# LRU and S5 stages: GpSimd's low parts of a weight unit in four operations of 256 columns instead of one of 1024

## The chip, the cores and the metric

The kernel runs on one core of a Trainium2 chip. The core has a matrix engine (TensorE, PE in the profile, with its weight loads as PEld), a vector engine (VectorE, DVE), an engine for activation functions (ScalarE, ACT), a programmable engine (GpSimd, POOL) and a queue engine that issues DMAs (SyncE, SP). Each engine works through its own list of instructions in order; semaphores tie the lists together. The metric is the device time of one execution in microseconds. Before the change it is 2983.23 us, the median of 3 runs (2980.91 to 2985.93).

## What is computed

One layer of a hybrid backbone: an input modulated by adaLN goes through three recurrent branches (gated linear attention, S5, RG-LRU), which share one input projection; then come the branch projections, a gated merge, LayerNorm, and an MLP with another LayerNorm. A context of 128 tokens and 1024 latent tokens are worked on together (1152 columns). What matters here is that the columns of the input projection are computed branch by branch, all in float32:

```python
def mixer(h, lw, init):
    proj = h @ lw["w_in"]
    q, k, v, r, glr, u, lx, ly, gates = jnp.split(proj, _in_splits(), axis=-1)
    ...
    ys_f, sr_f, si_f = s5_scan(ug, ...)
    ...
    xc = centred_depthwise_conv(lx, lw["lru_conv_w"], lw["lru_conv_b"]).astype(F32)
    ga = jnp.einsum("btnc,encd->btend", xb, lw["lru_w_a"].astype(F32)) + lw["lru_b_a"]
    ...
    hf, lf = rglru_scan(xc, ga[:, :, 0], gi[:, :, 0], lam[0], lru0[:, 0])
    hb, lb = rglru_scan(_flip(xc), ...)
    y_lru = ((hf + _flip(hb)) * jax.nn.gelu(ly.astype(F32))).astype(dt)
    g_gla, g_s5, g_lru = jnp.split(jax.nn.sigmoid(gates), 3, axis=-1)
```

## The kernel before

The program has four stages, one after the other, with a barrier of all engines between them: `modulate_and_lru`, `gla`, `s5_and_gates` and `merge_and_mlp`. In all of them float32 products are made on TensorE from split operands: a float32 value is the sum of a high part that TensorE multiplies at full rate and of a low part (the value minus its high part), and a product is three matmuls, high x high, high x low and low x high.

The weights come in units of 128 partitions x 1024 columns (`UW`), which are eight 128 x 128 blocks. A unit gives 128 output columns for all 1152 tokens, in three bands of 384 (`NB`, `BW`); a band is 8 x 3 = 24 matmuls into one bank of PSUM. `Stream` keeps two buffers of each of raw unit, high part and low part. A unit's way is:

1. SyncE loads it into `w_raw` (`load`, L154), once the low part of the unit two before it is made (`split_done`).
2. In the LRU and S5 stages ScalarE copies it into `w_hi` (`split_hi`, L177), once the bands of the unit two before it are done.
3. GpSimd makes `w_lo = w_raw - w_hi` (`split_lo`, L182), once `hi_done` says so, and raises `split_done`.
4. TensorE waits for `split_done` ahead of the unit's first band (L391 in LRU, L1750 in S5), then runs its three bands.

`split_lo` is used in two stages only. The `gla` stage and `merge_and_mlp` make their low parts in lines of their own (L973, L169, L2551).

**LRU.** 12 blocks of 128 channels; block i has unit 2i for `lx` and unit 2i+1 for `ly`. TensorE's order is x bands of block i+1 between the gates of block i (L421 to L423), then the y bands of block i+1. VectorE does the convolution of block i+1 (L607, and three dependent operations of 1155 columns, L610), its low part `xc_lo` (L620, L621), and the scans of block i (L646) and the output `lru_y` (L656, L657). ScalarE evacuates the banks (L480), makes the sigmoids (L510), decays (L519) and high parts. GpSimd's list is the low parts of two units and then `lw_lo`, 128 x 512 (L368), for each block. At the end of the stage the first three units of `gla` (24 to 26) are split here too, and two of them multiplied; the last block's scans, `lru_y` and its store end the stage.

**S5.** 32 units: 8 for `u` and 24 for the gates. In its first 200 us VectorE builds tables and powers, one dependent operation after the other (up to L2165), then for each of 16 batches of groups the output weights `ca` (L2189 to L2194) and the states (L2204 to L2230). TensorE's bands are laid between the small products of the batches: the transposes of GpSimd's input weights (L1767), `inputs`, `lag_blocks` (L1794, which need `ca`) and `outputs`. GpSimd makes a batch's input weights (six operations of 512 columns, L1704 to L1709) in the same list as the low parts of the units.

Of the kernel before, what the change touches and what calls it, by code (L numbers as in the profile page):

```python
# [7 lines left out]
F32 = mybir.dt.float32  # L8
# [3 lines left out]
ALU = mybir.AluOpType  # L12
# [44 lines left out]
UW = 1024  # L57
# [71 lines left out]
class Stream:  # L129
# [49 lines left out]
    def split_lo(self, pool, u, par):  # L179

        pool.wait_ge(self.hi_done, u + 1)
        pool.tensor_tensor(self.lo[par][:], self.raw[par], self.hi[par][:].bitcast(F32),  # L182
                           ALU.subtract).then_inc(self.split_done, 1)

    def project(self, pe, u, par, q, rhi, rlo, set_=None, nk=KD, k0=0, wait_split=True, start=True, stop=True,
                free=None):
# [3069 lines left out]
```

## Time and profile before

| | us |
|---|---|
| median of 3 runs | 2983.23 |
| lowest and highest | 2980.91, 2985.93 |
| the profiled execution | 2990.47 |
| its span, first to last instruction | 2988.7 |
| TensorE busy in the span | 2812.8 (94%) |
| VectorE busy | 1819.2 (61%) |
| ScalarE busy | 1137.7 (38%) |
| GpSimd busy | 812.1 (27%) |
| the 57 low parts of L182 | 170.4 |

The stages stand in the span at 0 to 480 us (modulation, then LRU), 480 to 985 (GLA), 985 to 1560 (S5 and gates) and from there to the end (merge and MLP). A time in the trace is counted from the span's start. In a timeline row stand the start, the duration, engine, line, operation, output <- inputs and shapes, and in square brackets the time that the engine sat idle before it and what released it. Matmuls overlap, so the duration of one is longer than the distance to the next.

### The profile page before, as it was taken

Reading aid. Unit: us, or ns where it says so; the run is one execution under the profiler, and the core shown is the slowest. Engines: PE = TensorE matmul, PEld = TensorE weight load, DVE = VectorE, ACT = ScalarE, POOL = GpSimd, SP = SyncE. Lnnn points to the kernel's source line nnn. Section 1 sums busy time; section 2 is a strip of 40 time slices with the busy share of each in tenths; the row PEclk is TensorE's granted clock in tenths of the full one; section 3 lists DMA queues with packets and bytes.
Section 4 is the critical chain, followed back from the end, with each engine's and each line's share of the span. In section 5 each row is a group of like instructions: output and inputs, shape, how many; then the busy total and the mean of one; then the engine's idle time right before and its main releaser. Section 6 shows DMA issues by size and latency. Waiting matters only on the chain. (4 is left out here: it accounts for less than half of the span.)

```text
span 2988.7 us, 41328 instructions
## 1 busy us (share of the span) xinstructions
PE 2812.8 (94%) x16768; PEld 2747.4 (92%) x16768; DVE 1819.2 (61%) x2422; ACT 1137.7 (38%) x1709; POOL 812.1 (27%) x381
## 2 busy tenths in 40 slices
PE   6999997899999798999979999999999999999996
PEld 6999997789889798999979999999999999999996
DVE  7688885455444699999956546788642232223226
ACT  2798984343434323444433101003652112211224
POOL 0223321101110135555504344343111111111123
PEclk9999998999999899999989999999999999999998
DMA  5112111001110344444435446444111111111111
GB/s 225 54 52 67 62 48 60 29 24 50 49 33 25 100 154 164 121 121 121 121 111 178 169 142 206 143 133 165 36 36 43 43 43 43 43 43 43 43 42 65
DMA packets 111177, 257.78 MB, mean 86 GB/s; under 512 B 20960, under 2 KB 54752, under 8 KB 110752
## 3 DMA queue, kind: packets, MB, share of 16 engines
q1 hardware_dynamic: 100608, 214.19, 23.0%
q10 hardware_dynamic: 10400, 41.24, 3.8%
q8 instruction: 117, 1.92, 0.3%
q14 instruction: 52, 0.43, 0.0%
HBM read 199.01 MB, written 56.37 MB: 85 GB/s over the span
## 5 line engine op out<-in xcount | busy, mean ns | idle before, releaser
L2621 PE MATMUL bank<-yhi,w_hi 128*128 128x384 f32 x1560 | 525.6, 337 | 5.8 <-POOL w_lo L2551 3.5
L2621 PE MATMUL bank<-ylo,w_hi 128*128 128x384 f32 x1560 | 522.1, 335 | 0.0
L2621 PE MATMUL bank<-yhi,w_lo 128*128 128x384 f32 x1560 | 522.0, 335 | 0.0
L2551 POOL TENSOR_TENSOR w_lo<-w_raw,w_hi 128x1024 fp32r<-128x1024 f32 x69 | 169.3, 2454 | 681.7 <-ACT w_hi L2729 681.7
L182 POOL TENSOR_TENSOR w_lo<-w_raw,w_hi 128x1024 fp32r<-128x1024 f32 x57 | 170.4, 2990 | 605.7 <-ACT w_hi L177 605.5
L2588 PE MATMUL bank<-yhi,w_hi 128*128 128x384 f32 x864 | 291.1, 337 | 28.4 <-POOL w_lo L169 24.0
L2621 PEld LDWEIGHTS bank<-yhi,w_hi 128*128 128x128 f32 x1560 | 293.7, 188 | 9.9 <-POOL w_lo L2551 4.4
L2621 PEld LDWEIGHTS bank<-ylo,w_hi 128*128 128x128 f32 x1560 | 293.5, 188 | 1.2 <-issue 0.3
L2621 PEld LDWEIGHTS bank<-yhi,w_lo 128*128 128x128 f32 x1560 | 293.5, 188 | 0.0
L2588 PE MATMUL bank<-ylo,w_hi 128*128 128x384 f32 x864 | 289.8, 335 | 0.0
L2588 PE MATMUL bank<-yhi,w_lo 128*128 128x384 f32 x864 | 289.8, 335 | 0.0
L1750 PE MATMUL bank<-hhi,w_hi 128*128 128x384 f32 x768 | 266.1, 346 | 11.0 <-SPq L1568 8.2
L3040 DVE SCALAR_TENSOR_TENSOR x<-bank,mod,x 128x384 f32<-128x384 f32 (+2 forms) x256 | 126.1, 515 | 240.3 <-PE bank L2621 240.0
L1750 PE MATMUL bank<-hhi,w_lo 128*128 128x384 f32 x768 | 259.7, 338 | 0.0
L1750 PE MATMUL bank<-hlo,w_hi 128*128 128x384 f32 x768 | 259.2, 337 | 0.0
L3029 DVE TENSOR_TENSOR mrg_scr<-gt 128x384 f32<-128x384 f32 x96 | 53.6, 558 | 282.8 <-ACT yhi L2757 282.7
L391 PE MATMUL bank<-hhi,w_hi 128*128 128x384 f32 x624 | 210.9, 338 | 10.1 <-DVE hlo L696 10.1
L391 PE MATMUL bank<-hhi,w_lo 128*128 128x384 f32 x624 | 210.5, 337 | 0.0
L391 PE MATMUL bank<-hlo,w_hi 128*128 128x384 f32 x624 | 210.4, 337 | 0.0
L2729 ACT ACTIVATE w_hi<-w_raw 128x1024 fp32r<-128x1024 f32 x69 | 72.6, 1052 | 326.7 <-PE bank L2621 315.0
L2588 PEld LDWEIGHTS bank<-yhi,w_hi 128*128 128x128 f32 x864 | 163.1, 189 | 31.9 <-POOL w_lo L169 25.3
L1750 PEld LDWEIGHTS bank<-hhi,w_hi 128*128 128x128 f32 x768 | 146.1, 190 | 18.9 <-SPq L1568 9.2
(433 smaller groups left out, 6618.8 us busy)
## 6 DMA issues: line engine op xcount, KB each, us to landing
w_raw<-in_mlp_units SPq DMA_DIRECT2D x64, 512.0 KB, 3.6
w_raw<-in_s_units SPq DMA_DIRECT2D x32, 512.0 KB, 4.5
mrg_scr<-in_w_ada_rows SPq DMA_DIRECT2D x32, 512.0 KB, 3.7
mid_gates<-gate ACTq DMA_DIRECT2D x24, 576.0 KB, 3.3
gt<-mid_gates SPq DMA_DIRECT2D x24, 576.0 KB, 4.1
w_raw<-in_gla_units SPq DMA_DIRECT2D x25, 512.0 KB, 3.9
w_raw<-in_lru_units SPq DMA_DIRECT2D x24, 512.0 KB, 4.0
x<-in_x_t SPq DMA_DIRECT2D x16, 576.0 KB, 10.0
```

Of the source, the lines that this page charges most:

```text
L182: pool.tensor_tensor(self.lo[par][:], self.raw[par], self.hi[par][:].bitcast(F32), ALU.subtract).then_inc(self.split_done, 1)
L391: mm = pe.matmul(out, wts[u % 2][:, w], r[:, k, cols], start=(k == 0 and n == 0), stop=(k == KD - 1 and n == 2))
L1750: mm = pe.matmul(out, wts[par][:, w], r[:, k, cols], start=(k == 0 and x == 0), stop=(k == KD - 1 and x == 2))
L2551: pool.tensor_tensor(WLO[SLOT[u]], S.raw[u % 2], WHI[SLOT[u]].bitcast(F32), ALU.subtract).then_inc(S.split_done, 1)
L2588: mm = pe.matmul(out, wt[par][:, w], r[:, slot, cols], start=(k == 0 and n == 0), stop=(k == len(order) - 1 and n == 2))
L2621: mm = pe.matmul(out, wt[SLOT[u]][:, w], r[:, k, band_cols(b)], start=(k == first and y == 0), stop=(k == last and y == 2))
L2729: act.activation(WHI[SLOT[u]], S.raw[u % 2], ACT.Copy).then_inc(S.hi_done, 1)
L3029: st(dve.tensor_tensor(asq, r, r, ALU.mult))
L3040: ins = dve.scalar_tensor_tensor(x1[:, m, c0:c1], core.bank[n % 6][:, c0 - b * BW:c1 - b * BW], mod[:, 5 * KD + m, c:c + 1], x1[:, m, c0:c ...
```

## The change

`split_lo` issues four subtractions of 256 columns each, one after the other, where it issued one of 1024. The wait for the high part stays ahead of the first, and the semaphore `split_done` is raised by the last. So GpSimd's list has 57 x 4 = 228 operations in place of 57, 30 units of S5 and 27 of the LRU stage; the lists of the other engines are the same.

```diff
     def split_lo(self, pool, u, par):
 
         pool.wait_ge(self.hi_done, u + 1)
-        pool.tensor_tensor(self.lo[par][:], self.raw[par], self.hi[par][:].bitcast(F32),
-                           ALU.subtract).then_inc(self.split_done, 1)
+        for x in range(0, UW, UW // 4):
+            part = slice(x, x + UW // 4)
+            ins = pool.tensor_tensor(self.lo[par][:, part], self.raw[par][:, part], self.hi[par][:, part].bitcast(F32),
+                                     ALU.subtract)
+        ins.then_inc(self.split_done, 1)
```

## Rows read from the trace of the kernel before

**Rows 1.** Busy time by stretch: from:to, length, PE PEld DVE ACT POOL, PEclk, DMA share, GB/s.

```profile
65.00:445.00 380.00, 372.60 (x2113) 368.78 (x2112) 318.01 (x284) 329.47 (x455) 110.31 (x36) 0.99 0.18 56
...
985.00:1200.00 215.00, 195.65 (x1169) 191.67 (x1169) 191.08 (x285) 60.50 (x111) 79.50 (x41) 0.94 0.45 143
...
1200.00:1500.00 300.00, 300.00 (x2119) 288.82 (x2120) 287.20 (x290) 134.17 (x292) 151.25 (x88) 1.00 0.43 121
```

**Rows 2.** The changed line: count, ns min/median/max, and its waiters, of whom none is listed.

```profile
L182 POOL TENSOR_TENSOR w_lo<-w_raw,w_hi x57: 2363/2819/4243, 37.3 to 1509.9; 128x1024 fp32r<-128x1024 f32 x57
...
who waited for it (us, times):
```

**Rows 3.** Timeline of GpSimd, LRU stage.

```profile
71.22 1.29 POOL L368 TENSOR_TENSOR lw_lo<-lw_raw,lw_hi 128x512 fp32r<-128x512 f32 x1 [12.26 <-ACT lw_hi L467]
...
80.53 2.39 POOL L182 TENSOR_TENSOR w_lo<-w_raw,w_hi 128x1024 fp32r<-128x1024 f32 x1 [8.01 <-ACT w_hi L177]
...
129.37 4.23 POOL L182 TENSOR_TENSOR w_lo<-w_raw,w_hi 128x1024 fp32r<-128x1024 f32 x1 [13.56 <-ACT w_hi L177]
...
443.32 2.53 POOL L182 TENSOR_TENSOR w_lo<-w_raw,w_hi 128x1024 fp32r<-128x1024 f32 x1 [12.76 <-ACT w_hi L177]
```

**Rows 4.** Timeline of VectorE, LRU stage.

```profile
80.53 6.52 DVE L610 SCALAR_TENSOR_TENSOR xc<-lx,lru_params,xc 128x1155 f32<-128x1155 f32 x3
...
102.23 0.29 DVE L627 TENSOR_TENSOR it<-it,xc 128x128 f32<-128x128 f32 x1 [7.25 <-ACT it L510]
...
129.07 2.32 DVE L646 TENSOR_TENSOR_SCAN ht<-at,lru_params,it 128x1024 f32<-128x1024 f32 x1
...
131.67 3.15 DVE L656 TENSOR_TENSOR lru_y<-ht 128x1152 f32<-128x1152 f32 x1
...
146.39 1.26 DVE L627 TENSOR_TENSOR it<-it,xc 128x128 f32<-128x128 f32 x1
...
443.57 4.43 DVE L646 TENSOR_TENSOR_SCAN ht<-at,lru_params,it 128x1024 f32<-128x1024 f32 x1
...
450.03 1.36 DVE L657 TENSOR_TENSOR lru_y<-lru_y,ly 128x1152 f32<-128x1152 f32 x1
...
468.03 2.51 DVE L646 TENSOR_TENSOR_SCAN ht<-at,it 128x128 f32<-128x128 f32 x1
```

**Rows 5.** Timeline of TensorE, LRU stage and its end.

```profile
83.06 0.41 PE L391 MATMUL bank<-hhi,w_hi 128*128 128x384 f32 x1
...
90.02 0.41 PE L421 MATMUL bank<-xc_hi,lw_hi 128*128 128x384 f32 x1 [2.55 <-DVE xc_lo L621]
...
93.30 0.69 PE L421 MATMUL bank<-xc_hi,lw_hi 128*128 128x384 f32 x1 [1.24 <-ACT rt L510]
...
140.20 0.34 PE L391 MATMUL bank<-hhi,w_hi 128*128 128x384 f32 x1
...
481.75 0.66 PE L988 MATMUL bank<-hhi,w_hi 128*128 128x384 f32 x1 [10.12 <-ACT glr L1099]
```

**Rows 6.** Timeline of ScalarE, LRU stage's last block.

```profile
451.46 1.28 ACT L519 ACT_TABLE_LOAD   x1 [1.84 <-DVE lru_y L657]
```

**Rows 7.** Busy time by stretch, start of LRU; PEclk is the number after POOL's.

```profile
94.80:98.20 3.40, 3.40 (x12) 3.40 (x11) 0.19 (x3) 1.39 (x2) 1.93 (x1) 0.50 0.03 7
```

**Rows 8.** Timeline of TensorE, S5 setup.

```profile
1144.86 0.33 PE L1767 MATMUL bank<-s_ident,wtr 128*128 128x128 f32 x1 [2.38 <-POOLq L1710]
...
1156.98 0.64 PE L1794 MATMUL bank<-ca0r,bblk0r 128*32 128x128 f32 x2 [5.27 <-DVEq L2195]
...
1182.86 0.41 PE L1794 MATMUL bank<-ca1r,bblk1r 128*32 128x128 f32 x2 [2.51 <-DVEq L2195]
```

**Rows 9.** Timeline of GpSimd, S5 setup: first and last of twelve subtractions.

```profile
1012.51 2.58 POOL L182 TENSOR_TENSOR w_lo<-w_raw,w_hi 128x1024 fp32r<-128x1024 f32 x1 [20.79 <-ACT w_hi L177]
...
1170.36 2.92 POOL L182 TENSOR_TENSOR w_lo<-w_raw,w_hi 128x1024 fp32r<-128x1024 f32 x1 [6.80 <-ACT w_hi L177]
```

**Rows 10.** Timeline of VectorE, S5 setup, beside the first of them.

```profile
1012.75 2.63 DVE L2069 TENSOR_TENSOR pwi<-pwi,ptmp 128x256 f32<-128x256 f32 x1
```

## The prediction

> **What bounds the kernel now.** I read the stage table first, then the rows of the changed line, then the timelines of GpSimd, VectorE and TensorE where that line runs. The line touches the LRU stage (37 to 480 us) and the S5 stage (985 to 1560 us) alone. In both, TensorE is the bound nearly throughout: it is busy 372.60 of 380 us in the middle of LRU and 300.00 of 300 us in the second half of S5 [rows 1]. The low parts are not what it waits for: the 57 subtractions have an empty list of waiters [rows 2]. Unit 5's subtraction, 129.37 + 4.23 = 133.60 us, is used at 140.20, 6.6 us later [rows 3, 5]; in S5 a whole unit of three bands lies between a unit's high part and its use.
>
> TensorE does wait at five places, and each waits for a chain of VectorE or ScalarE: 2.55 us at 90.02 for VectorE's xc_lo, 1.24 us at 93.30, 10.12 us at 481.75 at the stage's end [rows 5], and in S5's setup 2.38 us at 1144.86 for GpSimd's input weights, then 5.27 and 2.51 us at 1156.98 and 1182.86 for VectorE's output weights [rows 8]. VectorE is busy 191.08 of the 215 us there [rows 1], in one dependent chain. What the change does to VectorE is the question, much more than what it does to GpSimd.
>
> **What the two engines do to each other.** The subtraction takes 2.36 us alone but 4.23 at 129.37. There VectorE was in a scan that ended at 131.39; GpSimd finished 2.2 us after that, and VectorE's next two-input operation, begun at 131.67, took 3.15 us for an own length of 1.36 (L657, same shape) [rows 3, 4]. So the two engines exclude each other, one whole operation at a time, in turn: VectorE's operation ran in effect from 131.67 + 3.15 - 1.36 = 133.46, and GpSimd held the way from 131.39 to 133.46, **2.07 us**. At 443.57 the same reads 4.43 - 2.32 = 2.11 us. Behind a 512-column GpSimd operation (L368) VectorE lost 1.26 - 0.29 = 0.97 us at 146.39 [rows 4]. From 512 to 1024 columns the hold grows in proportion, with no fixed part above zero.
>
> **The change part by part.** Each of 57 operations becomes four of 256 columns, with the semaphore on the last. No other engine's list changes.
>
> *GpSimd's own time.* 512 columns take 1.29 us and 1024 take 2.36 [rows 2, 3]: 2.1 ns a column and 0.22 us fixed. A piece is then 0.75 us, a unit 3.0 us in place of 2.36. GpSimd has idle time, so this costs nothing by itself.
>
> *The hold.* By the proportion a piece holds for 0.52 us, four for 2.07: VectorE loses as much in all as before, but in four portions with its own operations between them. The finish of a unit's low part moves back by up to three VectorE operations, 2 to 5 us. In LRU's middle that is covered by the 6.6 us of slack, and VectorE's gain at 131.67 is no one's gain while TensorE runs without a pause. In S5's second half the cover is a unit of 12 us or more. So zero in both; were the cover gone, every unit would stop TensorE for the excess.
>
> The Trainium skill, "SBUF — State Buffer", section "Who interferes with whom", says the same of the two engines: an exclusive pair, the later one fully blocked, for a whole instruction. The trace agrees on the turn-taking (3.15 us at 131.67), but its hold of 2.07 us is shorter than the 2.36 us that the instruction takes alone; held for the whole instruction, four pieces would cost more than one, which is the slower rival below.
>
> *LRU's start.* Unit 2's low part ends at 80.53 + 2.39 = 82.92 and its band begins at 83.06: slack 0.14 us [rows 3, 5]. Beside it VectorE's convolution, three dependent operations, takes 6.52 us from 80.53, so (6.52 - 2.07) / 3 = 1.48 each. In turns: the third ends at 80.53 + 3 x 1.48 + 3 x 0.52 = 86.5 (0.5 earlier than now) and the fourth piece at 87.1. TensorE's band starts at 87.2, 4.1 us late. Now it ends at 87.47 and is followed by 2.55 us of waiting; then it ends at 91.6, 1.6 after the 90.02 at which the gates began. ScalarE, which must evacuate that band before the sigmoids, starts them some 0.8 us later, so the wait that ended at 93.30 ends at 94.1. The clock comes in too: after those waits TensorE ran at half its clock (0.50, that is 1.2 GHz) to 98.2, 12 matmuls in 3.4 us [rows 7] where the band's 24 in 4.4 us make 19: 1.3 us lost there and 0.7 before. A wait that comes earlier brings that stretch forward into the band. Band slow and gates fast: +0.8 + 1.3 - 2.0 = **0**; bounds +2.3 (the fall comes twice) and -1.3 (it does not come). Later bands start from that, and nothing up to the stage's end absorbs it.
>
> *LRU's end.* The last two blocks are a chain VectorE, ScalarE, VectorE, and TensorE waits 10.12 us for its end. Unit 25's subtraction (443.32) stands ahead of a scan and delays it by 2.11 us; ScalarE then waits 1.84 us for lru_y, which ends at 450.03 + 1.36 [rows 3, 4, 6]. In pieces the scan loses 0.52; the second to fourth fall around the copies and the two products that make lru_y, where small gaps take up some: I put 0.6 us of the 2.07 as gained. Unit 26 stands ahead of a 128-column scan (2.51 us at 468.03) with all four pieces still before the end: 0.2 us gained. Together **-0.8 us**, between -1.5 and 0.
>
> *S5's setup.* Twelve subtractions, from 1012.51 to 1170.36 [rows 9], fall before the output weights of 1182.86, each taking about 2.07 us from VectorE's chain (2.63 us for a 256-column operation at 1012.75) [rows 10]. Four holds of 0.52 are the same; each of three more seams can hide in a gap between dependent operations, some 0.03 us. I take 0.1 us per unit, 12 x 0.1 = **-1.2 us**. The bounds: a piece at 0.4 us and better hidden gains far more, but TensorE can move up only by the 2.51 us and by what it saves at 1156.98, about 1.9: -4.4. On the other side 0.1 us for each of three extra changes of hand, the spread of the readings of the hold, makes 3.6. GpSimd's input weights, queued behind units 9 and 11, come about 3.4 us later at 1144.86, since pieces now take turns with 2048-column operations. The 5.27 us wait at 1156.98 covers that; without it TensorE would lose the 3.4.
>
> **The sum:** 0 - 0.8 - 1.2 = -2.0 us. The profiled execution took 2990.47 us (span 2988.7) and would take 2988.5. It stood 7.2 above the median of the three runs, 2983.23, so the forecast is **2981 us**, of its own between 2976 and 2989.
>
> **The rivals.**
> 1. *A piece holds for its whole duration.* Then four cost 4 x 0.75 = 3.0 us in place of 2.07, 0.9 more for each unit. S5: 12 x 0.9 = +11, all of it before the wait at 1182.86; LRU's end -0.8 + 1.8 = +1, its start +0.8. About +12.5: **2996 us**, slower. For it: GpSimd pays its fixed 0.2 us each time. Against it: 0.97 us for 512 columns, whose operation takes 1.29 alone. It decides from a hold of 0.64 us a piece.
> 2. *VectorE's short operations slip into the seams.* Where S5's chain consists of 64- to 256-column operations, a piece's start-up is free time for it. S5 reaches its cap of -4.4, LRU's end -1.5, its start -1.3: -7.2, **2976 us**, faster. For it: GpSimd's 0.22 us fixed part lies outside the hold. Against it: operations of 1024 and 2048 columns fill half the chain and leave no gap.
> 3. *No turns: the four run back to back and keep the way.* Then nothing changes but GpSimd's length, and unit 2 is 0.5 us late: **2984 us**, no difference. Against it: the 512-column operation follows unit 6's subtraction on GpSimd without a pause, and VectorE's last convolution step still had its turn between them, before it lost 0.97 us to the second at 146.39 [rows 4].
>
> **How the numbers follow.** Forecast 0.62, rivals 0.14, 0.14 and 0.10. About 0.2% (6 us) is what a measurement can tell from no change: faster means under 2977.3, slower over 2989.2. Rival 2 is faster, rival 1 slower, each with 0.02 of the forecast's own tails: 0.16 faster, 0.68 the same, 0.16 slower. The range runs from rival 2, less the 1 to 2 us between runs, to the forecast's upper end with the same allowance: 2974 to 2991; rival 1 and half of rival 2's far side are left out.
>
> **What would show it.** GpSimd's rows of 256 columns at 0.6 to 0.8 us alone, and with VectorE's operations between them where both work. VectorE's 3.15 at 131.67 becomes some 1.9, and its 4.43 scan 2.8. TensorE's band after 83 us starts at about 87 and waits for w_lo L182, where no one did. The half-clock stretch after 91 us comes earlier. In S5 TensorE's wait for the input weights grows to about 6 us, the next falls below 2, and the band after 1183 starts within 2 us of where it did. Wrong would be: TensorE waiting for low parts in LRU's middle, VectorE losing over 2.5 us per unit, or no alternation.

## The result and the profile after

| | before | changed kernel |
|---|---|---|
| median, us | 2983.06 (6 runs) | 2973.51 (6 runs) |
| lowest and highest, us | 2980.91, 2990.00 | 2971.38, 2980.78 |
| the profiled execution, us | 2990.47 | 2975.48 |
| its span, us | 2988.7 | 2973.7 |

The ratio is 0.9968, with a 95% interval of 0.9953 to 0.9984: faster, by some 9.5 us, where 2 us were forecast. A second measurement with more runs (below) gave 0.9987 (0.9978 to 0.9996). The two intervals overlap between 0.9978 and 0.9984; weighted by their runs the mean is (6 x 0.9968 + 11 x 0.9987) / 17 = 0.998, a gain of about 6 us. Beside the second measurement the kernel before had a median of 2980.45 us and the changed one of 2977.34.

The changed line and its waiters, as in [rows 2] (count, ns min/median/max; lines of the changed kernel are those of before plus 3):

```profile
L184 POOL TENSOR_TENSOR w_lo<-w_raw,w_hi x228: 727/1252/2788, 37.1 to 1502.3; 128x256 fp32r<-128x256 f32 x114
...
who waited for it (us, times):
  PE bank L394: 3.7, 1
```

A piece takes 0.73 us where nothing is in its way, and one place in the program waits for a low part, once. The busy times by stretch that answer to [rows 1]:

```profile
65.00:445.00 380.00, 371.69 (x2113) 368.28 (x2113) 297.37 (x283) 329.80 (x456) 158.46 (x106) 1.00 0.17 56
985.00:1200.00 215.00, 201.54 (x1238) 198.24 (x1239) 193.16 (x294) 63.06 (x115) 104.02 (x80) 0.97 0.48 149
1200.00:1500.00 300.00, 300.00 (x2121) 288.62 (x2119) 287.07 (x291) 135.12 (x298) 178.59 (x138) 1.00 0.42 120
```

In LRU's middle VectorE's busy time fell from 318.01 to 297.37 us and TensorE's stayed: a gain for no one. In S5's setup TensorE fits 1238 matmuls into the 215 us that held 1169, though S5 also began 4 us earlier there. Counted from TensorE's first band of S5 on, before and then after:

```profile
991.34:1191.34 200.00, 186.99 (x1095) 183.45 (x1096) 180.59 (x273) 53.80 (x100) 76.77 (x39) 0.95 0.47 148
```

```profile
987.31:1187.31 200.00, 188.85 (x1142) 186.03 (x1144) 181.28 (x277) 58.57 (x108) 103.80 (x79) 0.97 0.48 151
```

TensorE sat idle for 13.0 of these 200 us before and for 11.2 after, and its mean clock rose from 0.95 to 0.97.

VectorE in the places of [rows 4], then in S5's table building: a scan, the two products of `lru_y`, then a 1024-column product with pieces beside it and the same alone.

```profile
79.89 5.57 DVE L613 SCALAR_TENSOR_TENSOR xc<-lx,lru_params,xc 128x1155 f32<-128x1155 f32 x3
...
442.83 2.75 DVE L649 TENSOR_TENSOR_SCAN ht<-at,lru_params,it 128x1024 f32<-128x1024 f32 x1
...
446.21 1.81 DVE L659 TENSOR_TENSOR lru_y<-ht 128x1152 f32<-128x1152 f32 x1 [0.27 <-issue]
448.06 1.78 DVE L660 TENSOR_TENSOR lru_y<-lru_y,ly 128x1152 f32<-128x1152 f32 x1
...
1072.31 1.64 DVE L2165 TENSOR_TENSOR tabq<-tabq,mul 128x1024 f32<-128x1024 f32 x1
...
1094.19 1.22 DVE L2165 TENSOR_TENSOR tabq<-tabq,mul 128x1024 f32<-128x1024 f32 x1
```

The scan lost 2.75 - 2.32 = 0.43 us (before 2.11), `lru_y`'s products 0.45 and 0.42 each (own length 1.36 by [rows 4]), the table product 1.64 - 1.22 = 0.42. So the two engines do alternate piece by piece, and **a 256-column piece holds VectorE for 0.43 us, not 0.52**.

GpSimd, four pieces in a row: unit 2 at LRU's start, unit 25 at its end, and units 9 and 11 of S5 beside VectorE's 2048-column operations, ahead of the input weights.

```profile
79.89 6.15 POOL L184 TENSOR_TENSOR w_lo<-w_raw,w_hi 128x256 fp32r<-128x256 f32 x4 [7.83 <-ACT w_hi L177]
...
442.58 6.04 POOL L184 TENSOR_TENSOR w_lo<-w_raw,w_hi 128x256 fp32r<-128x256 f32 x4 [11.27 <-ACT w_hi L177]
...
1096.97 9.67 POOL L184 TENSOR_TENSOR w_lo<-w_raw,w_hi 128x256 fp32r<-128x256 f32 x4 [8.30 <-ACT w_hi L177]
...
1121.93 7.44 POOL L184 TENSOR_TENSOR w_lo<-w_raw,w_hi 128x256 fp32r<-128x256 f32 x4 [3.98 <-ACT w_hi L177]
```

TensorE at the places of [rows 5] and [rows 8]:

```profile
86.19 0.41 PE L394 MATMUL bank<-hhi,w_hi 128*128 128x384 f32 x1 [3.69 <-POOL w_lo L184]
...
94.76 0.45 PE L424 MATMUL bank<-xc_hi,lw_hi 128*128 128x384 f32 x1 [1.02 <-ACT rt L513]
...
479.49 0.66 PE L991 MATMUL bank<-hhi,w_hi 128*128 128x384 f32 x1 [8.60 <-ACT glr L1102]
...
1141.93 0.47 PE L1770 MATMUL bank<-s_ident,wtr 128*128 128x128 f32 x1 [5.85 <-POOLq L1713]
...
1173.66 0.41 PE L1797 MATMUL bank<-ca1r,bblk1r 128*32 128x128 f32 x2 [3.05 <-DVEq L2198]
```

LRU's start waits for the low part, LRU's end waits 8.60 us in place of 10.12 (the kernel before, profiled again, waited 8.81 there), the input weights' wait grew to 5.85 us, and the 5.27 us wait for the first output weights is gone. The clock after the new wait (number after POOL's), as in [rows 7]:

```profile
87.00:90.40 3.40, 3.40 (x12) 3.40 (x12) 3.09 (x12) 2.31 (x4) 0.00 (x0) 0.51 0.70 231
```

**Where the time went.** The stages are cut at TensorE's first band of each (L988, L1750, L2588 of the kernel before). The kernel before was profiled a second time, in the run before_again:

| us | before | before_again | changed | changed, again |
|---|---|---|---|---|
| start of GLA | 481.75 | 477.86 | 479.49 | 481.05 |
| GLA | 509.59 | 511.12 | 507.82 | 510.79 |
| S5 and gates | 582.36 | 579.16 | 575.42 | 576.40 |
| merge and MLP, to the end | 1415.0 | 1411.6 | 1411.0 | 1410.7 |
| span | 2988.7 | 2979.7 | 2973.7 | 2978.9 |

The profiled execution of before was a long one. S5 is shorter in both executions after than in both before, by 2.8 us or more; of the others only merge and MLP is, by 0.6 us or more. The 15.0 us between the two first profiles also hold 1.8 of GLA and 4.0 of merge and MLP, which the change doesn't touch.

### The profile page after: what moved, and what is told of

It is laid out like the page before. It is cut to its first block and busy times, and to the rows that moved or that the text cites. A ratio compares the mean times of both kernels' runs of the same rounds, so it can differ in the third digit from the quotient of the medians.

```text
span 2973.7 us, 41499 instructions
## 1 busy us (share of the span) xinstructions
PE 2799.2 (94%) x16768; PEld 2736.8 (92%) x16768; DVE 1788.5 (60%) x2422; ACT 1138.0 (38%) x1709; POOL 921.3 (31%) x552
## 5 line engine op out<-in xcount | busy, mean ns | idle before, releaser
L184 POOL TENSOR_TENSOR w_lo<-w_raw,w_hi 128x256 fp32r<-128x256 f32 x228 | 304.9, 1366 | 502.0 <-ACT w_hi L177 501.8
L2554 POOL TENSOR_TENSOR w_lo<-w_raw,w_hi 128x1024 fp32r<-128x1024 f32 x69 | 169.1, 2451 | 678.2 <-ACT w_hi L2732 678.2
L2624 PEld LDWEIGHTS bank<-ylo,w_hi 128*128 128x128 f32 x1560 | 293.3, 188 | 1.1
L2591 PEld LDWEIGHTS bank<-ylo,w_hi 128*128 128x128 f32 x864 | 163.0, 189 | 0.0
```

The source lines that it names most:

```text
L184: ins = pool.tensor_tensor(self.lo[par][:, part], self.raw[par][:, part], self.hi[par][:, part].bitcast(F32), ALU.subtract)
L2554: pool.tensor_tensor(WLO[SLOT[u]], S.raw[u % 2], WHI[SLOT[u]].bitcast(F32), ALU.subtract).then_inc(S.split_done, 1)
L2591: mm = pe.matmul(out, wt[par][:, w], r[:, slot, cols], start=(k == 0 and n == 0), stop=(k == len(order) - 1 and n == 2))
L2624: mm = pe.matmul(out, wt[SLOT[u]][:, w], r[:, k, band_cols(b)], start=(k == first and y == 0), stop=(k == last and y == 2))
```

## The experiments

**Theory A:** the gain is VectorE's, in S5's setup, since pieces hold it for less in all. **Theory B:** it comes from half-clock stretches in stages that the change doesn't touch. In all of these kernels the number of pieces `n` is chosen by stage and unit:

```diff
-        for x in range(0, UW, UW // 4):
-            part = slice(x, x + UW // 4)
+        n = ...
+        for x in range(0, UW, UW // n):
+            part = slice(x, x + UW // n)
```

where `self.name` is the stage's name, "lru" or "s5", which the constructor now keeps, and each diff below is the line that takes the place of the one with `n`. "Chain" is the time from VectorE's first power (L2064 of before) to the end of its first and of its second output weights (L2194). For the changed kernel these rows give 1146.09 + 1.17 - 1003.59 = 143.67 us for the first:

```profile
1003.59 0.23 DVE L2067 TENSOR_TENSOR pwr<-pwr 128x64 f32<-128x64 f32 x1
...
1146.09 1.17 DVE L2197 SCALAR_TENSOR_TENSOR ca0i<-ca0i,catmp 128x576 f32<-128x576 f32 x1
```

| run | pieces LRU; S5 | ratio to before (95%) | median | chain, us | S5, us |
|---|---|---|---|---|---|
| before_again | 1; 1 | - | 2981.4 (one) | 148.7, 173.7 | 579.2 |
| s5_only | 1; 4 | 0.9985 (0.9976 to 0.9994) | 2977.0 | 143.7, 169.9 | 574.0 |
| s5_setup_only | 1; 4 to unit 13 | 0.9990 (0.9981 to 0.9999) | 2977.4 | 142.3, 166.9 | 571.8 |
| s5_rest_only | 1; 4 from unit 14 | 0.9998 (0.9989 to 1.0007) | 2981.8 | 148.7, 173.9 | 576.5 |
| lru_only | 4; 1 | 1.0003 (0.9994 to 1.0012) | 2982.1 | 148.7, 173.7 | 576.7 |
| unit2_whole | 4, unit 2 in 1; 4 | 0.9982 (0.9972 to 0.9992) | 2979.0 | 144.0, 169.2 | 572.5 |
| two_pieces | 2; 2 | 1.0003 (0.9994 to 1.0011) | 2984.4 | 146.4, 174.5 | 581.4 |
| s5_eight | 4; 8 | 0.9970 (0.9959 to 0.9981) | 2974.5 | 136.6, 161.8 | 572.8 |
| after_again | 4; 4 | 0.9987 (0.9978 to 0.9996) | 2977.3 | 143.7, 169.7 | 576.4 |
| eight_setup_only | 1; 8 to unit 13 | 0.9983 (0.9974 to 0.9992) | 2975.2 | 136.6, 161.8 | 573.5 |
| eight_setup_lru_end | 4 from unit 24; 8 to 13 | 0.9971 (0.9961 to 0.9981) | 2972.3 | 137.3, 162.5 | 572.6 |
| eight_setup_lru_four | 4; 8 to 13 | 0.9977 (0.9967 to 0.9987) | 2976.1 | 137.3, 162.7 | 573.0 |
| lru_end_only | 4 from unit 24; 1 | 0.9999 (0.9990 to 1.0007) | 2983.0 | 148.7, 173.7 | 580.3 |
| lru_end_eight | 8 from unit 24; 1 | 0.9995 (0.9986 to 1.0004) | 2981.7 | 148.7, 173.7 | 580.1 |
| lru_again | 4; 1 | 0.9991 (0.9982 to 1.0000) | 2982.6 | 148.4, 174.3 | 581.9 |
| eight_setup_end_eight | 8 from unit 24; 8 to 13 | 0.9973 (0.9964 to 0.9982) | 2976.8 | 136.6, 161.9 | 574.3 |
| sixteen_setup | 1; 16 to unit 13 | 0.9997 (0.9988 to 1.0007) | 2979.1 | 126.1, 161.2 | 575.9 |

Only ratios compare between rows; the runs of before that belong to them had medians of 2980.2 to 2984.5 us. One profile gives one execution: with the units of S5's setup whole the stage took from 576.5 to 582.4 us (seven profiles), with four pieces in its setup from 571.8 to 576.4 (five).

### By stage

```diff
+        n = 4 if self.name == "s5" else 1
```


> Four pieces in the S5 stage alone, the LRU stage's subtractions whole. Theory A (VectorE loses less per unit: its rows after the change read 0.43 us a piece, 1.7 us a unit in place of 2.1): S5's setup 12 x 0.37 = 4.4 us shorter and one half-clock stretch less behind it, so about 6 us faster than the kernel before, with the LRU stage as before. Theory B (the difference is where half-clock stretches fall, in stages that the change does not touch): no steady gain, a difference within 3 us of none, and VectorE's chain in S5 no shorter.


```diff
+        n = 4 if self.name == "lru" else 1
```


> Four pieces in the LRU stage alone. Theory A: the chain at the stage's end 1.5 us shorter and its start 0 to 0.7 us, so about 2 us faster than the kernel before, S5 as before (third wait at lag_blocks 2.5 us). Theory B: within 3 us of no change, of either sign, and no difference at the LRU stage's end.

before_again is the kernel before, unchanged.

> The kernel before, profiled once more. It tells how far two profiles of one program differ stage by stage. Theory A: LRU, S5's setup and VectorE's chain within 1 us of the first profile; GLA, and merge and MLP, which the change leaves alone, may differ by some 2 to 5 us, as half-clock stretches fall elsewhere. Theory B: the touched stages differ as much as between before and after, 5 us in S5.

Theory A holds for S5: alone it gives 0.9985, and its chain is 4 to 5 us shorter. TensorE gets that time in two ways. From its first band of S5 to the second output weights (L1794) it takes 190.4 us in the mean of the seven profiles with the setup's units whole and 185.4 in that of the five with four pieces there. In the first 200 us of the stage it sits idle for 12.4 and 9.7 us, and its mean clock is 0.96 and 0.97. So some 2.7 of the 5 us are less waiting; the rest goes with shorter half-clock stretches, which these clocks of two digits place at about 2 us.

LRU's part missed A's forecast: no change. In it the last block's chain (end of `lru_y` to end of `lru_y`) is 23.73 us against 24.42, yet the median doesn't show it. Nor do the profiles: GLA starts at 477.8 to 481.8 us with LRU's units whole (seven profiles, mean 479.7) and at 479.1 to 481.1 with four pieces in all of them (six, mean 479.7). The kernel before alone covers nearly all of that range. In before_again TensorE was back at its full clock in the stretch of [rows 7], and GLA began 3.9 us earlier than in the first profile:

```profile
94.80:98.20 3.40, 3.40 (x22) 3.40 (x21) 0.00 (x0) 0.74 (x3) 2.40 (x1) 1.00 0.00 0
```

### Within S5

```diff
+        n = 4 if self.name == "s5" and u <= 13 else 1
```


> Four pieces for units 2 to 13 of S5 alone, those that stand ahead of the second batch's output weights. Theory A: all of S5's gain, about 6 us, since TensorE waits for VectorE there and nowhere later. A rival (VectorE's time in S5's second half counts as well): less than half of it.


```diff
+        n = 4 if self.name == "s5" and u > 13 else 1
```


> Four pieces for units 14 to 31 of S5 alone. Theory A: no change, within 2 us, though VectorE loses less there too, since TensorE never waits in that stretch. The rival: the larger part of S5's gain, 3 us or more.

The units up to the second output weights carry S5's gain (0.9990, within the interval of s5_only); the others give 0.9998, nothing, as expected.

### LRU's start

```diff
+        n = 1 if self.name == "lru" and u == 2 else 4
```


> The changed kernel, but unit 2 of LRU, whose band waited 3.69 us for its fourth piece, in one operation. If that wait costs time, the start of LRU becomes 1 to 3 us shorter than in the changed kernel. If it only takes the place of the later waits for xc_lo and for the sigmoids and moves the half-clock stretch, as I hold, the first block ends within 1 us of the changed kernel, and the total is the same, some 9.5 us below the kernel before.

The total is that of the changed kernel (0.9982; 0.9987 in after_again), within intervals of 0.001 (3 us) to either side. The waits at LRU's start are the old ones again, 2.55 us at 89.64 for `xc_lo` and 1.11 us for the sigmoids, and GLA starts at 479.75 us against 479.49 with unit 2 in pieces. So no cost of the wait for the low part is seen, and it stands in the place of that for `xc_lo`; a cost of a microsecond or two, such as the working's bound of 2.3 us, could not be told from none here.

### How the hold depends on the size

```diff
+        n = 2
```


> Two pieces of 512 columns in both stages. A line through the holds of 1024 columns (2.1 us) and of 256 (0.43) has 2.17 ns a column and -0.12 us for each operation: 512 columns hold for 0.98, two for 1.96, so 0.12 us gained per unit, a third of what four pieces give: S5's setup 12 x 0.12 = 1.5 us shorter, LRU's end 0.4, about 2 to 3 us faster than the kernel before. If instead only the smallest pieces slip between VectorE's operations, no gain.


```diff
+        n = 8 if self.name == "s5" else 4
```


> Eight pieces of 128 columns in S5, four in LRU. By the same line a piece holds for 0.16 us, eight for 1.3, so 0.4 us less per unit than four pieces: S5's setup 12 x 0.4 = 5 us shorter than in the changed kernel, if TensorE finds no other wait. The rival: GpSimd's own time per piece, 0.47 us, and its turns behind 2048-column operations make its input weights so late (several us more than the 5.85 us of wait with four pieces) that TensorE waits for them and the gain is lost: no faster than the changed kernel.

Two pieces, forecast to gain 2 to 3 us, give nothing that shows. The first chain is only 2.3 us shorter than in before_again, the second not at all, and TensorE waits 6.07 us for the second output weights. Eight pieces shorten both by 12 us. With pieces of 128 columns beside them, products of 1024 columns lose 1.37 - 1.22 = 0.15 us:

```profile
1010.84 1.37 DVE L2081 TENSOR_TENSOR bbr<-sm,bbr 128x1024 f32<-128x1024 f32 x1
...
1013.64 1.37 DVE L2083 TENSOR_TENSOR bbr<-bbr,ptmp 128x1024 f32<-128x1024 f32 x1
```

Next to the shortest durations of the subtraction (0.45 us for 128 columns) the holds read:

| columns | alone, us | hold, us | difference |
|---|---|---|---|
| 1024 | 2.36 | 2.07 | 0.29 |
| 512 | 1.29 | 0.97 | 0.32 |
| 256 | 0.73 | 0.43 | 0.30 |
| 128 | 0.45 | 0.14 | 0.31 |

Each GpSimd operation keeps some **0.30 us in which it doesn't hold VectorE**. A unit costs VectorE 2.07, 4 x 0.43 = 1.72 or 8 x 0.14 = 1.12 us; over the eleven units ahead of the first output weights that is 3.9 and 10.5 us less, where the chains show 5.0 and 12.1; the 1.1 and 1.6 us left over are not accounted for. Little of the second step reaches the time (S5 takes 572.8 us in place of 575.4), since TensorE's only wait left there, after the stage's first 20 us, is for GpSimd's input weights:

```profile
1141.95 0.47 PE L1771 MATMUL bank<-s_ident,wtr 128*128 128x128 f32 x1 [4.59 <-POOLq L1714]
```

The ratio of s5_eight, 0.9970, lies 5 us below that of after_again. But 5 of its 7 runs had a mean clock of 0.980 or above, against 1 of 11, so it isn't taken as the gain of eight pieces over four; eight_setup_only below, with no such run in 11, has 0.9983.

### The changed kernel again, and eight pieces in the setup alone

> The changed kernel once more, beside the kernel before, in more rounds. Sum of the parts as measured (S5 alone 0.9985, LRU alone 1.0003): 0.9985 to 0.999, some 3 to 5 us faster than before. Rival, the two parts give more together than alone, because a start of S5 that comes earlier shortens the untouched GLA stage: 0.9968 again, some 9 us, with a GLA stage of 507 to 508 us in the profile where the parts alone had 511.


```diff
+        n = 8 if self.name == "s5" and u <= 13 else 1
```


> Eight pieces of 128 columns for units 2 to 13 of S5, every other unit in one operation. If a 128-column piece holds VectorE for 0.14 us, a unit costs 8 x 0.14 = 1.1 us in place of 2.08, twelve units 11.5 us; VectorE's chain up to the first output weights takes 136 to 137 us in place of 148.5. TensorE has no wait for output weights left and is bound by the input weights at about 1142 us, so the S5 stage takes 570 to 573 us (before 579 to 582) and the time is 5 to 8 us below before. Rival, the later end of GpSimd's own list eats it: the S5 stage takes 577 us or more and the time is within 3 us of before.


```diff
+        n = 8 if self.name == "s5" and u <= 13 else 4 if self.name == "lru" and u >= 24 else 1
```


> The same, and four pieces for the three units (24 to 26) at the end of the LRU stage. The last block's chain falls from 24.4 to 23.7 us as in the kernel with pieces in LRU alone, and the start of LRU stays as before: 0.7 us faster than eight pieces in S5's setup alone. Rival: nothing, since the untouched GLA stage behind it varies by 3 us with the point at which it starts.


```diff
+        n = 8 if self.name == "s5" and u <= 13 else 4 if self.name == "lru" else 1
```


> Eight pieces in S5's setup and four for all units of the LRU stage, one operation elsewhere. If LRU's pieces give nothing by themselves (1.0003 alone), this stands within 1 us of eight pieces in the setup alone. Rival, they are worth more beside the pieces in S5: about 10 us below before, as the kernel with eight pieces in all of S5 and four in LRU (0.997).

after_again stands at the sum of the parts, 0.9987, and its GLA stage took 510.8 us: the rival with 507 to 508 us falls. What differs between the two profiles of this same kernel is the granted clock in GLA (0.97 and 0.95, after the DVE, ACT and POOL columns). The changed kernel, first profile:

```profile
500.00:980.00 480.00, 431.48 (x2797) 402.61 (x2796) 227.76 (x485) 190.31 (x238) 54.71 (x22) 0.97 0.12 36
```

and the same in after_again:

```profile
500.00:980.00 480.00, 438.21 (x2809) 410.23 (x2807) 226.44 (x482) 187.57 (x235) 54.77 (x22) 0.95 0.11 35
```

Four of the first six runs of the changed kernel had a mean granted clock of 0.981, and one of the eleven in after_again. The four took 2971.4 to 2975.5 us, the other two 2976.8 and 2980.8. I take a part of the first 9.5 us for theory B, then, which a second measurement doesn't repeat. Eight pieces in the setup meet their expectation (0.9983; S5 at 573.5 us, where 570 to 573 were forecast). With pieces in LRU too they read 0.9971 and 0.9977, which leaves open whether LRU adds anything.

### Whether LRU's end changes the clock behind it

In the runs up to here a mean clock of 0.980 or above was commoner in kernels with four pieces at LRU's end (23 of 64 runs) than in the others, the kernel before among them (4 of 143). Theory C: the shorter wait at the stage's end does that. Rival D: chance.

```diff
+        n = 4 if self.name == "lru" and u >= 24 else 1
```


> Four pieces for units 24 to 26, at the end of the LRU stage, and one operation everywhere else. The last block's chain falls from 24.4 to 23.7 us and TensorE's wait at the start of GLA from some 10 to 8.6 us. Theory C: the shorter wait makes it likelier that GLA gets few half-clock stretches (34 us in place of 51 to 58 in the profiles so far, a GLA stage of 507.7 in place of 511 us); then a third or more of the runs have a granted clock of 0.980 or above, where the kernel before has it in about 1 run of 30, and the median is 1.5 to 3 us below before. Rival D: the clock's pattern in GLA has nothing to do with the pieces; 0.7 us below before at most, and no more runs at 0.980 than before has.


```diff
+        n = 8 if self.name == "lru" and u >= 24 else 1
```


> The same three units in eight pieces. At 0.14 us a piece units 25 and 26 hold VectorE for 1.1 us in place of 2.08 each, where four pieces hold it for 1.7: the last block's chain is at most 0.6 us a unit shorter than with four, 23.1 to 23.7 us, and the wait at the start of GLA 7.5 to 8.6 us. Theory C: at least as many runs at a clock of 0.980 as with four pieces, 2 to 4 us below before. Rival D: 1 us below before or nothing.

lru_again has the line of lru_only.

> Four pieces in all of LRU, one in S5, a second time, on the same chip as the two above. If the start of LRU costs what its end gives back: 1 to 2 us more than lru_end_only. If pieces at the start are free: the same time as lru_end_only. The first time it gave 1.0003, no change.


```diff
+        n = 8 if self.name == "s5" and u <= 13 or self.name == "lru" and u >= 24 else 1
```


> Eight pieces for units 2 to 13 of S5 and for units 24 to 26 of LRU: the sum of eight pieces in S5's setup alone (0.9983, 5 us) and of eight at LRU's end; Theory C: 0.9965 to 0.9972, 8 to 10 us below before, with over half of the runs at a clock of 0.980 or above. Rival D: 0.998, 6 us.

The wait at the start of GLA is as forecast with four pieces, shown first, and below the forecast with eight; the kernel before has 10.12 or 8.81 us there:

```profile
479.56 0.66 PE L992 MATMUL bank<-hhi,w_hi 128*128 128x384 f32 x1 [8.62 <-ACT glr L1103]
```

```profile
476.57 0.66 PE L992 MATMUL bank<-hhi,w_hi 128*128 128x384 f32 x1 [6.50 <-ACT glr L1103]
```

Theory C's numbers do not come: 0.980 or above in 2 of 12, 0 of 11, 3 of 11 and 2 of 11 runs of the four kernels (none of 35 of before), and the three with LRU alone read 0.9999, 0.9995 and 0.9991. Together with lru_only LRU's part is worth -1 us, give or take 1.5. D's "no more runs than before" doesn't fit well either: with four pieces it is 5 of 23 against none of 35. Whether pieces there make a high clock commoner stays open; the gain of 1.5 to 3 us that C wanted from lru_end_only isn't seen.

### Where small pieces stop

```diff
+        n = 16 if self.name == "s5" and u <= 13 else 1
```


> Sixteen pieces of 64 columns for units 2 to 13 of S5, one operation elsewhere. The holds read so far are the duration alone less a constant: 2.36 - 2.08, 1.29 - 0.97, 0.73 - 0.43 and 0.45 - 0.14, each about 0.30 us. A 64-column piece, by the same line 0.31 us alone, should then hold VectorE for 0.0 to 0.02 us: VectorE's chain up to the first output weights takes 148.5 - 12 x 2.08 = 123.5 to 128 us (136.6 with eight pieces), the chain to the second 149 to 153. TensorE stays bound by the input weights, so the time is that of eight pieces, 0.9975 to 0.9985, or 1 to 2 us more, since GpSimd's own list grows by 12 x 16 x 0.31 - 12 x 2.36 = 31 us. Rival: every change of hands costs at least 0.1 us; then a unit costs 1.6 us or more, the chain takes 142 us or more, longer than with eight, and the time is 2 us or more above that of eight pieces.

A 64-column piece takes 0.31 us alone, as forecast (310 ns is the shortest in the row below, which also counts undivided units), and the chain fell to 126.1 us, in the forecast of a constant that doesn't hold the way; the rival's 142 is excluded. Part of that fall is not the hold, though: the second batch's input weights, which take VectorE's way too, now come after the first output weights. The time gives the gain back (0.9997), more than forecast: it is the rival's time, by another cause. GpSimd itself is late: TensorE waits 5.01 and 3.09 us for units' low parts.

```profile
L185 POOL TENSOR_TENSOR w_lo<-w_raw,w_hi x237: 310/502/4342, 37.1 to 1502.7; 128x64 fp32r<-128x64 f32 x96, 128x1024 fp32r<-128x1024 f32 x23
```

```profile
1102.22 0.69 PE L1754 MATMUL bank<-hhi,w_hi 128*128 128x384 f32 x1 [5.01 <-POOL w_lo L185]
...
1133.28 0.47 PE L1754 MATMUL bank<-hhi,w_hi 128*128 128x384 f32 x1 [3.09 <-POOL w_lo L185]
```

**The lowest times** are those of eight pieces in S5's setup with pieces at LRU's end: 0.9971 and 0.9973 in its two forms, 8.0 to 8.6 us below the kernel before (s5_eight, at 0.9970, can't be told from them). Beside after_again on the same chip the first form stood 5 us lower (2972.29 against 2977.34 us), with intervals that just touch (0.9961 to 0.9981 and 0.9978 to 0.9996). They are the lowest of many, and 6 of the 9 runs of the first had a clock of 0.980 or above. That they beat eight pieces in the setup alone (0.9974 to 0.9992) isn't shown.

## Why the prediction missed

**The step that failed is the hold**, "in proportion, with no fixed part above zero", and through it the term of S5's setup. From 0.97 at 512 columns it took 0.52 us for 256. The piece holds for 0.43. The rows for the right reading stood in the prediction: 2.36 - 2.07 = 0.29 and 1.29 - 0.97 = 0.32 [rows 2 to 4], the same difference twice. A straight line through its two holds (2.07 at 1024 columns, 0.97 at 512) gives 0.42 at 256. "Own duration less 0.30" would have given 0.75 - 0.30 = 0.45 us a piece, and (2.07 - 1.8) x 12 = 3.2 us in S5 where -1.2 was put. Measured are a chain 4 to 5 us shorter and, with S5's pieces alone, a gain of 4.5 us (0.9985; 3.0 for the setup alone, 0.9990). The working also let TensorE move up only by what it saves in waits; about 2 of the 5 us by which the setup's matmuls come earlier go with a clock that it didn't count.

With 4.5 us in that place the sum would have been 2983.23 - 0.8 - 4.5 = 2977.9 us, inside the stated range. So the mis-sized term takes the time to the lower part of the range; that the first median lies half a microsecond below it goes with the four runs at a clock of 0.981, and the second measurement (2977.34) lies inside.

**Rival 2**, with a chance of 0.14, had the constant outside the hold, its S5 term (-4.4) and nearly its time; the time in part by luck, as the 2.8 us that it put on LRU don't show. Its argument was the wrong way round. The pieces save beside operations of 1024 to 2048 columns, which lose 0.42 to 0.45 us to each where they do not overlap the one ahead. Beside short ones they save little: in S5's first unit four 256-column operations of 0.42 us took these times, 2.05 us lost in all, where the undivided subtraction cost one of them 2.63 - 0.42 = 2.21 [rows 10].

```profile
1006.45 0.97 DVE L2068 TENSOR_TENSOR ptmp<-pwi 128x256 f32<-128x256 f32 x1
1007.34 0.96 DVE L2069 TENSOR_TENSOR pwi<-pwr,pwi 128x256 f32<-128x256 f32 x1
1008.22 0.96 DVE L2070 TENSOR_TENSOR ptmp<-pwi,pwr 128x256 f32<-128x256 f32 x1
1009.21 0.84 DVE L2071 TENSOR_TENSOR pwr<-pwr,ptmp 128x256 f32<-128x256 f32 x1
```

**Rival 1** (held for the whole duration, 2996 us) is refuted: 0.43 us, under its threshold of 0.64. The Trainium skill, "SBUF — State Buffer", section "Who interferes with whom", has the pair held "for the whole instruction". By the durations in these traces it isn't: 2.07 of 2.36 us, and 0.43 of 0.73. That one engine blocks the other, as that section of the Trainium skill also states, is in the rows shown. **Rival 3** (no turns) is refuted by the same rows.

**Point by point.**
- *GpSimd's own time:* 0.75 us forecast, 0.73 measured. Right.
- *The waits of TensorE:* the list of five left some out, such as 2.13 us at 440.72 for ScalarE's sigmoids and 2.85 us at 1004.88 for its gates. No term of the sum hung on these two.
- *LRU's start, 0:* not contradicted, and not settled. The band began at 86.19 (87.2 forecast) after 3.69 us of waiting (4.1), the half-clock stretch moved into it (0.51 from 87.0), and unit2_whole shows no net cost, within 3 us. The wait forecast to end at 94.1 ended at 94.76. But the half-clock stretch that the working moves about belongs to one execution of the kernel before; in the other it had ended by 94.8, and GLA began 3.9 us earlier.
- *LRU's end, -0.8:* the mechanism is right, the last block's chain is 0.7 us shorter. From the start of the scan at 443.57 to the end of its block's `lru_y` the time fell from 7.82 to 7.01 us; in before_again, where that scan wasn't held (2.33 us), it was 7.13. So the end gained 0.8 to 1.5 us by the execution that one compares with, and no median shows it. ScalarE's row of [rows 6] came 1.5 us earlier (0.7 of it because the block ran earlier), though its wait grew, since GpSimd's pieces now fall on the products of `lru_y`:

```profile
449.92 1.28 ACT L522 ACT_TABLE_LOAD   x1 [2.72 <-DVE lru_y L660]
```

- *S5's setup, -1.2:* mis-sized, as above. The input weights' wait of about 6 us came (5.85), and the wait that was to cover it disappeared. The band of the second output weights was to start within 2 us of where it did; counted from the stage's start it came 5.2 us earlier (1182.86 - 991.34 = 191.5, now 1173.66 - 987.31 = 186.3), with 3.05 us of waiting left.
- *Steady LRU and S5's second half, 0:* right (s5_rest_only 0.9998; VectorE's 20 us in LRU's middle are no one's gain, as TensorE stayed at 371.69 of 380 us).
- *The range* ended at 2974, half a microsecond above the first median.

## What to carry to other kernels

When two engines exclude each other, plot the hold against the operation's own duration, at two sizes, before scaling it: a constant in the duration that lies outside the hold makes smaller pieces cheaper for the other engine. How small is a balance, since the cutting engine's own list gets longer with every piece: here four and eight pieces gained where VectorE's chain set the end (eight not clearly more than four), two did nothing that shows, and at sixteen GpSimd was late itself. Cut only where the other engine is on the critical path, and take a gain of a few tenths of a per cent from many runs, as the stages that an edit doesn't touch can move by as much.

## What was not expected of the hardware

- Some 0.30 us of each GpSimd subtraction, at every size from 128 to 1024 columns, don't hold VectorE; at 64 columns that would be the whole duration (0.31 us), and the chain of sixteen_setup fits a hold near nothing.
- VectorE loses about 0.1 us more to a piece where its operations would have overlapped: 0.54 to 0.55 us in the first three rows of 256 columns above, each begun 0.08 us before the one ahead had ended, and 0.42 in the fourth, which began after.
- With unchanged instructions GLA took from 507.6 to 513.4 us in the profiles. Two executions of one kernel had 507.8 us at a mean clock of 0.97 and 510.8 at 0.95. LRU's start varies in the same way, between a clock of 0.50 and of 1.00 in one stretch of two executions of the kernel before.
